# Two query blocks in one value product: a change in the heads stage of a two-model transformer kernel

## The chip, the cores and the metric

The kernel runs on one core of a Trainium2 chip. The metric is the device time of one execution in microseconds (us). The core has a matmul engine (PE, TensorE), a vector engine (DVE), a scalar engine (ACT), a general engine (POOL) and a DMA queue (SP). Each engine works through its own instructions in the order in which the program gives them, and engines wait for each other by semaphores. PE writes to PSUM, which has eight banks of 512 fp32 columns in each partition; DVE and ACT read it out into the working memory (SBUF).

## The reference

Two networks run one after the other. The second has a convolution layer and an attention layer, each with a mixture of experts behind it. The change is in the attention layer's heads: 8 heads, 1024 tokens and 16 meta tokens ahead of them (1040 keys), query blocks of 128, a causal mask, all in fp32.

```python
def causal_block_attention(q_nope, q_rope, k_nope, k_rope, v):
    ...
        s = (jnp.einsum('bqhd,bkhd->bhqk', qn_b, k_nope)
             + jnp.einsum('bqhd,bkd->bhqk', qr_b, k_rope)).astype(jnp.float32) * scale
        s = jnp.where(kpos[None, :] <= qpos[:, None], s, -jnp.inf)
        p = jax.nn.softmax(s, axis=-1).astype(v.dtype)
        return jnp.einsum('bhqk,bkhd->bqhd', p, v)
```

Here q_nope and q_rope are products of a latent of 384 columns with w_uq, and k_nope and v are products of a latent of 256 columns with w_ukv. What comes after, unchanged, is the output product w_o, a router, 64 experts in fp32 and a last norm.

## The kernel before

The function `heads` does the eight heads as four pairs j, both heads h of a pair together. A pair begins with twelve `job`s (queries and keys out of the latents, into the four score banks `s_ps`), then goes through eight query blocks n = 0 to 7. Block n is the i-th block of tokens with i = 7 - n, so the first has all 1040 keys (nine key tiles: eight of 128 and the meta tile, number NB), and each one after it has 128 keys, one tile, less: 912, 784, 656, 528, 400, 272, 144.

The work of one block is a chain over three engines:

- PE, `score`: for both heads the products with k_nope (L2886), then those with k_rope (L2892). The first of them wait until the exponentials of both heads of the block before are done (`exped`), because the two heads' scores fill all of `s_ps`; for the last two blocks, which write to another part of the banks, they wait for the block two back.
- DVE, `biggest`: mask, maximum and its negative, head 0 and then head 1; ACT, `exponentials` (L2974, L2978): head 0 and head 1; DVE, `norms` (L3073, L3075): reciprocal of the sum and scaling of the probabilities `pr`.
- PE, `turn`: transposes of the key tiles of `pr`, in groups of up to four tiles, into one of the two banks of `t_ps` (L2910); ACT, `evacuate`: the group's copy to `pT` (L2990).
- PE, `mix`: one product of 128 columns for each key tile, values `vv` by `pT`, summed in a bank of `o_ps` for each head (L2920); DVE, `output`: its copy to `oT` (L3082).

The order is written out by hand. On PE, block n's k_nope products come first, then the first two groups of turns of block n-1 (`turn_ahead`), then block n's k_rope products, and then `mix_and_turn(n-1)`: the mixes of block n-1, each group followed by the turn two groups on. On ACT, `evacuate` of block n-1's head 0 stands ahead of block n's exponentials of head 0, and `evacuate` of head 1 ahead of those of head 1 (in blocks with few tiles one of its groups also ahead of head 0's).

The values `vv` of a pair are products of 256 columns (both heads), two key tiles to a group, in `t_ps` (L2862). Group 0 stands ahead of block 0's scores, groups 1 to 4 between block 0's and block 1's scores. DVE copies them out (`values_out`), ACT one of them.

In the trace every fp32 product shows as two records on PE: the 352 mix products of the stage are 704 records. The order lists below count products.

Of the kernel before, what the change touches and what calls it, by code (L numbers as in the profile page):

```python
# [11 lines left out]
P = 128  # L12
# [3 lines left out]
SEQ = 1024  # L16
# [2693 lines left out]
def heads(nc, D, pre, arena, cq, ckv, kr, oT, next_loads):  # L2710

    QT, CT = QR // P, KVR // P
    with Phase(nc, "hd") as ph:
# [12 lines left out]
        qr = carve(SEQ)  # L2726
# [3 lines left out]
        pT = carve(2, NB + 1, P)  # L2730
# [22 lines left out]
        V_TILES = [(0, 1), (2, 3), (4, 5), (6, 7), (NB,)]  # L2753
        NV = len(V_TILES)
        units = list(range(NB - 1, -1, -1))

# [21 lines left out]
        def tiles_of(i):  # L2778

            tiles = [(s, META + P * s) for s in range(i + 1)] + [(NB, 0)]  # L2780
            return [tiles[a:a + 4] for a in range(0, len(tiles), 4)]
# [4 lines left out]
        AHEAD = 2  # L2786

# [10 lines left out]
        def values_copy(g):  # L2798
            tiles = V_TILES[g]
            r = META if tiles[0] == NB else P  # L2800
            return (vv[0:r, tiles[0]:tiles[-1] + 1].rearrange("p s a b -> p (s a b)"), t_ps[0:r, g % 2, 0:2 * VD * len(tiles)])

        with nc.Block() as block:
# [29 lines left out]
            def _(pe):  # L2833
# [21 lines left out]
                def values(j, g):  # L2855
                    if g >= 2:
                        own, count = values_taken(j, g - 2)
                        pe.wait_ge(own, count)
                    for a, tile in enumerate(V_TILES[g]):
                        at = 0 if tile == NB else META + P * tile  # L2860
                        for k in range(CT):
                            last = mm(t_ps[:, g % 2, 2 * VD * a:2 * VD * a + 2 * VD], ckv[:, k, at:at + P],  # L2862
# [4 lines left out]
                def score(j, n, between=lambda: None):  # L2867
# [27 lines left out]
                def turn(j, n, h, g):  # L2895
# [3 lines left out]
                    if n == 0 and h == 0 and g == 0:  # L2899
                        if j == 0:  # L2900
                            pe.wait_ge(id_done, 2)
                        for last_group in (1, NV - 1):
                            own, count = values_taken(j, last_group)
                            pe.wait_ge(own, count)
                    q = NQ * j + quads_before(n, h) + g
                    if q >= 2:

                        pe.wait_ge(turned_out, q - 1)
                    for a, (s, at) in enumerate(tiles_of(i)[g]):
                        last = nc.tensor.transpose(t_ps[:, q % 2, P * a:P * a + P], pr[:, h, u % 2, at:at + P], ident[:])  # L2910
                    last.then_inc(turned, 1)

                def mix(j, n, h, g):
                    i, u = units[n], NB * j + n
# [3 lines left out]
                    end = len(tiles_of(i)) - 1  # L2918
                    for a, (s, at) in enumerate(tiles_of(i)[g]):
                        last = mm(o_ps[:, h, 0:P], vv[:, s, h], pT[:, h, 4 * g + a], start=(g == 0 and a == 0),  # L2920
                                  stop=(g == end and a == len(tiles_of(i)[g]) - 1))
                    if g == end:
                        last.then_inc(mixed, 1)
# [6 lines left out]
                def mix_and_turn(j, n):  # L2930
# [1425 lines left out]
```

## Time and profile before

| what | us |
|---|---|
| time, median of 3 runs | 2758.47 |
| lowest and highest | 2757.05, 2759.87 |
| span of the profiled execution | 2760.1 |
| heads stage, first product to last copy | 1704.5 to 2077.8 |
| pair 0, from group 0 of its values to the same place in pair 1 | 1728.75 to 1821.69 |
| the same from pair 1 to pair 2 | 1821.69 to 1913.87 |
| first output product behind the heads | 2079.31 |
| first expert load behind the heads issued | 2079.86 |

The span is from the first to the last instruction of one execution; the profile gives no other time of that execution. It is 1.6 us above the median. The heads stage is about a seventh of the span. In the timeline view, a row is a run of like instructions of an engine: its start, its length (records overlap, so the next row can start before the end), the line, what is written from what, the count, and in brackets how long the engine sat idle before it and which engine ended that. The starts of following rows give the pace.

### The profile page before, as it was taken

What the parts mean: (1) busy time and instruction counts of PE and PEld (TensorE: products, weight loads), DVE (VectorE), ACT (ScalarE), POOL (GpSimd) and SP (SyncE); (2) the same over time, 40 slices, a digit from 0 to 9 for tenths busy, and PEclk for the clock granted to TensorE, in tenths of its full rate; (3) what the DMA queues carried; (4) which work ended last, traced back from release to release, by engine and by line L of the source; (5) the groups of instructions that cost most, each with busy time, mean ns of one, the idle gap of its engine ahead of it and who ended that gap; (6) DMA issues with size and microseconds to landing.
All of it is one profiled execution on the core that took longest, in us unless ns stands there. A gap on an engine that the chain in (4) does not pass through costs nothing. (4 is left out here: it accounts for less than half of the span.)

```text
span 2760.1 us, 39501 instructions
## 1 busy us (share of the span) xinstructions
PE 2466.4 (89%) x16330; PEld 1535.8 (56%) x16330; DVE 1066.0 (39%) x2180; ACT 541.8 (20%) x1226; POOL 342.3 (12%) x365
## 2 busy tenths in 40 slices
PE   9999988898999998987777899999999989777776
PEld 5444567547888655554444455766674555444443
DVE  3473654666555653211111154445545431111113
ACT  1312455210000011111111141322331111111112
POOL 3321002400000211111111100000003111111110
PEclk9999999999999999999999999999999999999998
DMA  3111010230113136999999970000113499999998
GB/s 118 35 38 53 5 48 5 79 114 34 43 46 119 71 135 246 420 424 425 425 425 426 405 304 24 17 25 8 52 45 137 159 401 425 425 425 426 425 424 341
DMA packets 88726, 566.06 MB, mean 205 GB/s; under 512 B 19408, under 2 KB 19568, under 8 KB 59344
## 3 DMA queue, kind: packets, MB, share of 16 engines
q1 hardware_dynamic: 63504, 506.86, 45.1%
q0 software_dynamic: 20144, 38.79, 3.7%
q10 hardware_dynamic: 4896, 17.83, 1.6%
q8 instruction: 133, 2.18, 0.3%
q14 instruction: 49, 0.40, 0.0%
HBM read 529.06 MB, written 65.01 MB: 215 GB/s over the span
## 5 line engine op out<-in xcount | busy, mean ns | idle before, releaser
L3249 PE MATMUL ex__h_ps<-all__arena,ex__xT 128*64 128x256 f32 x3392 | 406.8, 395 | 108.1 <-DMA all__arena<-in_w_up_t 84.0
L3249 PEld LDWEIGHTS ex__h_ps<-all__arena,ex__xT 128*64 128x64 f32 x3392 | 249.7, 142 | 277.2 <-DMA all__arena<-in_w_up_t 123.3
L3300 DVE COPY ex__ysb<-ex__y_ps 128x512 f32<-128x512 f32 x64 | 44.3, 692 | 493.0 <-PE ex__y_ps L3269 483.0
L3269 PE MATMUL ex__y_ps<-b__w,ex__hT 128*64 128x512 f32 x640 | 146.8, 600 | 27.7 <-issue 27.7
L3429 POOL DMA_INDIRECT b__rows<-s_hn,mo__queue x60 | 60.6, 1010 | 746.0 <-PE ex__x_ps L3242 746.0
L3291 DVE TENSOR_TENSOR ex__hs<-ex__sg,ex__h_ps 128x256 f32<-128x256 f32 x64 | 27.0, 421 | 305.4 <-PE ex__h_ps L3249 305.4
L2534 PE MATMUL cm__acc<-all__arena,cw__w 128*128 128x260 f32 x576 | 136.0, 386 | 2.6 <-PEq L84 2.3
L2534 PE MATMUL cm__acc<-all__arena,cm__sums 128*128 128x260 f32 x576 | 134.3, 383 | 0.0
L2534 PEld LDWEIGHTS cm__acc<-all__arena,cw__w 128*128 128x128 f32 x576 | 110.4, 192 | 20.4 <-issue 3.3
L2534 PEld LDWEIGHTS cm__acc<-all__arena,cm__sums 128*128 128x128 f32 x576 | 109.5, 190 | 17.2 <-issue 0.3
L3282 ACT COPY ex__xT<-ex__x_ps 128x512 f32<-128x512 f32 x64 | 37.4, 585 | 381.0 <-PE ex__x_ps L3242 381.0
L3269 PEld LDWEIGHTS ex__y_ps<-b__w,ex__hT 128*64 128x64 f32 x640 | 48.8, 138 | 105.3 <-issue 102.8
L2920 PE MATMUL hd__o<-all__arena 128*128 128x128 f32 x704 | 96.4, 282 | 6.4 <-ACT all__arena L2990 6.4
L2920 PEld LDWEIGHTS hd__o<-all__arena 128*128 128x128 f32 x704 | 85.0, 191 | 21.5 <-ACT all__arena L2990 14.9
L3249 PE MATMUL ex__h_ps<-mo__wx,ex__xT 128*64 128x256 f32 x704 | 80.8, 382 | 15.0 <-DMA mo__wx<-in_w_gate_t 8.9
L1955 POOL MEMSET mo__ident<- 128x128 f32 x2 | 0.4, 204 | 735.5 <-POOLq L84 735.5
L2075 PE MATMUL pb__acc<-b__w,all__arena 128*128 128x512 f32 x192 | 87.9, 603 | 1.8 <-PEq L84 1.8
L3297 ACT COPY ex__ysb<-ex__y_ps 128x512 f32<-128x512 f32 x64 | 37.5, 586 | 258.1 <-PE ex__y_ps L3269 250.4
L374 PE MATMUL fr__acc<-X__xT,fr__w 128*128 128x512 f32 x192 | 85.3, 594 | 0.0
L3242 PE MATMUL ex__x_ps<-mo__ident,b__rows 128*128 128x128 f32 x512 | 75.7, 292 | 8.6 <-PEq L84 8.6
L3242 PEld LDWEIGHTS ex__x_ps<-mo__ident,b__rows 128*128 128x128 f32 x512 | 63.2, 195 | 34.0 <-issue 34.0
L3434 POOL DMA_INDIRECT s_ys<-ex__ysb,mo__queue x64 | 64.3, 1005 | 110.0 <-DVE ex__ysb L3300 92.9
(550 smaller groups left out, 4111.2 us busy)
## 6 DMA issues: line engine op xcount, KB each, us to landing
all__arena<-in_w_up_t SPq DMA_DIRECT2D x62, 2048.0 KB, 44.1
all__arena<-in_w_gate_t SPq DMA_DIRECT2D x40, 2048.0 KB, 43.2
b__w<-in_w_down_t SPq DMA_DIRECT2D x40, 2048.0 KB, 44.6
mo__wx<-in_w_gate_t SPq DMA_DIRECT2D x22, 2048.0 KB, 44.0
all__arena<-in_w_down_t SPq DMA_DIRECT2D x22, 1024.0 KB, 38.8
mo__wx<-in_w_down_t SPq DMA_DIRECT2D x20, 1024.0 KB, 44.2
all__arena<-s_ys SPq DMA_DIRECT2D x15, 1024.0 KB, 11.3
cw__w<-in_conv_w_in_t SPq DMA_DIRECT2D x24, 512.0 KB, 4.5
```

Of the source, the lines that this page charges most:

```text
L374: last = mm(acc[:, bank], weight[:, k], moving(k), start=(first and k == 0), stop=(k == HKT - 1), skip_group_check=not first)
L2075: last = mm(acc[:, bank], weight[:, k], moving[:, k], start=(first and k == 0), stop=(last_here and k == HK - 1), skip_group_check=not first)
L2534: last = nc.tensor.matmul(bank(u, x), weight(k), moving(k, c), start=(k == 0), stop=(k == HK - 1))
L2920: last = mm(o_ps[:, h, 0:P], vv[:, s, h], pT[:, h, 4 * g + a], start=(g == 0 and a == 0), stop=(g == end and a == len(tiles_of(i)[g]) - 1))
L3242: last = nc.tensor.transpose(x_ps[:, k // 4, P * (k % 4):P * (k % 4) + P], xe[:, b, k::KT], ident[:])
L3249: last = nc.tensor.matmul(h_ps[half, c, DE * b:DE * b + DE], xT[:, b, k, half], slots[c][:, n, k], start=(k == 0), stop=(k == KT - 1))
L3269: last = nc.tensor.matmul(y_ps[half, c], hT[:, b, k, half], rows[k][:, n, 512 * c:512 * c + 512], start=(k == 0), stop=(k == 1))
L3282: return nc.scalar.copy(xT[:, b, 0:4].rearrange("p k q -> p (k q)"), x_ps[:, 0])
L3297: return nc.scalar.copy(ysb[:, b, 0:512], y_ps[:, 0])
L3300: return nc.vector.tensor_copy(ysb[:, b, 512:], y_ps[:, 1])
L3429: g.indirect_dma_start(xe[:, p % 2], None, hn_dram[:, :], bass.IndirectOffsetOnAxis(ap=queue[:, 0, p:p + 1], axis=0), bounds_check=T - 1, ...
L3434: g.indirect_dma_start(y_rows[:, :], bass.IndirectOffsetOnAxis(ap=queue[:, 1, p:p + 1], axis=0), ysb[:, p % 2], None, bounds_check=2 * T - ...
```

## The change

Blocks are taken in pairs m: block 2m (one key tile more) and block 2m+1. `pT` becomes twice as wide and holds, for each key tile, the two blocks' probabilities side by side; `mix` makes one product of 256 columns for each key tile that the two blocks share, and one of 128 columns for the tile that only block 2m has. Head 0's mixes of a pair of blocks stand in the step of block 2m+1, head 1's in the step of block 2m+2; after block 7 both heads' follow each other. A step's turns alternate with them (`turns_and_mixes`). The step of block 0 has no mixes; in their place, behind its first turn, stand the products of the last group of values (tiles 6 and 7), which stood ahead of block 1's scores. The meta tile comes first among the key tiles. `qr` moves from the shared arena to a tile of its own.

```diff
-        V_TILES = [(0, 1), (2, 3), (4, 5), (6, 7), (NB,)]
+        V_TILES = [(0, 1), (2, 3), (4, 5), (NB,), (6, 7)]
...
                 def values(j, g):
-                    if g >= 2:
+                    if g == LATE_V:
+                        pe.wait_ge(turned_out, NQ * j + BEFORE_LATE_V - 1)
+                    elif g >= 2:
...
                     if i == NB - 1:
-                        if j:
-                            pe.wait_ge(oout, 2 * u)
...
+                    if local < 2:
+                        own, count = values_taken(j, 2 + local)
+                        pe.wait_ge(own, count)
+                    elif local == BEFORE_LATE_V:
+                        pe.wait_ge(turned_out, q)
+                    elif local == BEFORE_LATE_V + 1:
+                        own, count = values_taken(j, LATE_V)
+                        pe.wait_ge(own, count)
+                    else:
                         pe.wait_ge(turned_out, q - 1)
...
+                def mix(j, m, h, g):
+                    n = 2 * m + 1
+                    i, pair = units[n], NM * j + m
...
                     pe.wait_ge(turned_out, NQ * j + quads_before(n, h) + g + 1)
-                    if u >= 1 and g == 0:
-                        pe.wait_ge(oout, 2 * (u - 1) + h + 1)
+                    if pair >= 1 and g == 0:
+                        pe.wait_ge(oout, 2 * (pair - 1) + h + 1)
                     for a, (s, at) in enumerate(tiles_of(i)[g]):
+                        mm(mixed_pair(h), vv[:, s, h], pT[:, h, 4 * g + a], start=(g == 0 and a == 0), stop=False)
+                    if g == QUADS[n] - 1:
+                        mm(mixed_pair(h)[:, P:2 * P], vv[:, i + 1, h], pT[:, h, i + 2, P:2 * P], start=False, stop=True,
+                           ).then_inc(mixed, 1)
...
+                def turns_and_mixes(j, n):
+                    turns = groups_of(n)[AHEAD:]
+                    m, h = (n - 1) // 2 if n % 2 else n // 2 - 1, 0 if n % 2 else 1
+                    if m < 0:
+                        turn(j, n, *turns[0])
+                        values(j, LATE_V)
+                        for group in turns[1:]:
+                            turn(j, n, *group)
+                        return
+                    for g in range(QUADS[2 * m + 1]):
+                        mix(j, m, h, g)
+                        if g < len(turns):
+                            turn(j, n, *turns[g])
...
                 def evacuate(j, n, h, quads):
-                    if u >= 1 and 0 in quads:
-                        act.wait_ge(mixed, 2 * (u - 1) + h + 1)
+                    if n % 2 == 0 and pair >= 1 and 0 in quads:
+                        act.wait_ge(mixed, 2 * (pair - 1) + h + 1)
...
-                        ahead = 1 if units[n - 1] < 4 else 0
+                        ahead = 1 if units[n - 1] < 4 and n % 2 == 0 else 0
...
                         biggest(j, n)
+                        if n == 1:
+                            values_out(j, LATE_V)
                         norms(j, n)
-                        output(j, n - 1)
+                        if n >= 2:
+                            output(j, n // 2 - 1, n % 2)
```

PE in the first pair, from block 0's k_rope scores to block 1's (`hd__t` is `t_ps`, `hd__s` is `s_ps`); before:

```order
L2862 MATMUL hd__t<-lt__wkv,lt__ckv 128x256 x14
L2886 MATMUL hd__s<-all__arena 128x512 x2
L2886 MATMUL hd__s<-all__arena 128x400 x2
L2910 MATMUL hd__t<-hd__ident,all__arena 128x128 x8
L2892 MATMUL hd__s<-lt__kr,all__arena 128x512 x2
L2892 MATMUL hd__s<-lt__kr,all__arena 128x400 x2
```

And after:

```order
L2881 MATMUL hd__t<-lt__wkv,lt__ckv 128x256 x10
L2903 MATMUL hd__s<-all__arena 128x512 x2
L2903 MATMUL hd__s<-all__arena 128x400 x2
L2933 MATMUL hd__t<-hd__ident,all__arena 128x128 x8
L2909 MATMUL hd__s<-lt__kr,hd__qr 128x512 x2
L2909 MATMUL hd__s<-lt__kr,hd__qr 128x400 x2
L2933 MATMUL hd__t<-hd__ident,all__arena 128x128
L2881 MATMUL hd__t<-lt__wkv,lt__ckv 128x256 x4
L2933 MATMUL hd__t<-hd__ident,all__arena 128x128 x9
```

Four value products have left the place ahead of block 1's scores (14 become 10) and stand behind them between turns, where a row of four mixes stood.

PE in the first pair, the step of block 1 behind the k_rope scores of block 2 up to block 3's first scores (`hd__o` is `o_ps`); before:

```order
L2920 MATMUL hd__o<-all__arena 128x128 x4
L2910 MATMUL hd__t<-hd__ident,all__arena 128x128 x4
L2920 MATMUL hd__o<-all__arena 128x128 x4
L2910 MATMUL hd__t<-hd__ident,all__arena 128x128 x4
L2920 MATMUL hd__o<-all__arena 128x128 x8
L2886 MATMUL hd__s<-all__arena 128x512 x2
L2886 MATMUL hd__s<-all__arena 128x144 x2
```

And after:

```order
L2947 MATMUL hd__o<-all__arena 128x256 x4
L2933 MATMUL hd__t<-hd__ident,all__arena 128x128 x4
L2947 MATMUL hd__o<-all__arena 128x256 x4
L2949 MATMUL hd__o<-all__arena 128x128
L2933 MATMUL hd__t<-hd__ident,all__arena 128x128 x4
L2903 MATMUL hd__s<-all__arena 128x512 x2
L2903 MATMUL hd__s<-all__arena 128x144 x2
```

The second of the two turns had eight mixes of 128 columns ahead of it and eight behind it. It now has eight of 256 columns and one of 128 ahead of it, and stands right ahead of block 3's scores.

DVE in the first pair, between block 1's last negated maximum and its norms; before:

```order
L3064 TENSOR_SCALAR hd__nm<-hd__mx 128x1
L3073 RECIPROCAL hd__rl<-hd__ls 128x1
L3075 TENSOR_SCALAR all__arena<-all__arena,hd__rl 128x912
L3073 RECIPROCAL hd__rl<-hd__ls 128x1
L3075 TENSOR_SCALAR all__arena<-all__arena,hd__rl 128x912
```

And after:

```order
L3101 TENSOR_SCALAR hd__nm<-hd__mx 128x1
L3083 COPY all__arena<-hd__t 128x512
L3110 RECIPROCAL hd__rl<-hd__ls 128x1
L3112 TENSOR_SCALAR all__arena<-all__arena,hd__rl 128x912
L3110 RECIPROCAL hd__rl<-hd__ls 128x1
```

The copy of the last value group (128x512) has moved to between block 1's maxima and its norms.

## Rows read from the trace of the kernel before

**Rows 1.** The page: its first line, and the mixes' weight loads (busy us, mean ns)

```profile
span 2760.1 us, 39501 instructions
...
L2920 PEld LDWEIGHTS hd__o<-all__arena 128*128 128x128 f32 x704 | 85.0, 191 | 21.5 <-ACT all__arena L2990 14.9
```

**Rows 2.** Stretches of one pair, of the experts: us, busy PE, PEld, DVE, ACT, POOL, clock, DMA

```profile
1798.00:1890.00 92.00, 89.96 (x473) 61.91 (x472) 46.42 (x121) 26.12 (x65) 0.00 (x0) 1.00 0.06 19
2300.00:2700.00 400.00, 319.91 (x2286) 183.47 (x2282) 46.54 (x78) 46.93 (x103) 50.44 (x50) 0.98 1.01 425
```

**Rows 3.** Timeline of PE in the heads: pair 0, and pair 1's values

```profile
1744.01 3.33 PE L2886 MATMUL hd__s<-all__arena 128*128 128x512 f32 x8 [0.48 <-ACT all__arena L2974]
...
1749.87 1.16 PE L2920 MATMUL hd__o<-all__arena 128*128 128x128 f32 x8
...
1754.29 0.27 PE L2910 MATMUL hd__t<-hd__ident,all__arena 128*128 128x128 f32 x1
...
1755.93 2.90 PE L2886 MATMUL hd__s<-all__arena 128*128 128x512 f32 x8 [0.25 <-ACT all__arena L2978]
...
1761.15 1.16 PE L2920 MATMUL hd__o<-all__arena 128*128 128x128 f32 x8
1762.14 0.60 PE L2910 MATMUL hd__t<-hd__ident,all__arena 128*128 128x128 f32 x4
1762.58 1.06 PE L2920 MATMUL hd__o<-all__arena 128*128 128x128 f32 x8
...
1764.33 2.05 PE L2920 MATMUL hd__o<-all__arena 128*128 128x128 f32 x16 [0.26 <-ACT all__arena L2990]
1766.22 2.37 PE L2886 MATMUL hd__s<-all__arena 128*128 128x512 f32 x8
...
1770.59 1.16 PE L2920 MATMUL hd__o<-all__arena 128*128 128x128 f32 x8
...
1775.20 2.23 PE L2886 MATMUL hd__s<-all__arena 128*128 128x512 f32 x8
...
1779.25 1.16 PE L2920 MATMUL hd__o<-all__arena 128*128 128x128 f32 x8
...
1783.39 1.51 PE L2886 MATMUL hd__s<-all__arena 128*128 128x400 f32 x4
...
1786.25 1.16 PE L2920 MATMUL hd__o<-all__arena 128*128 128x128 f32 x8
...
1789.79 1.08 PE L2886 MATMUL hd__s<-all__arena 128*128 128x272 f32 x4
...
1830.16 6.31 PE L2862 MATMUL hd__t<-lt__wkv,lt__ckv 128*128 128x256 f32 x28
1836.30 3.22 PE L2886 MATMUL hd__s<-all__arena 128*128 128x512 f32 x8
```

**Rows 4.** Timeline of ACT in the same stretch

```profile
1754.60 0.27 ACT L2990 COPY all__arena<-hd__t 128x128 f32<-128x128 f32 x1 [0.84 <-PE hd__t L2910]
1754.76 1.03 ACT L2978 ACTIVATE all__arena<-hd__s,hd__nm 128x912 f32<-128x912 f32 x1
...
1763.70 1.06 ACT L2990 COPY all__arena<-hd__t 128x512 f32<-128x512 f32 x2
1764.64 0.94 ACT L2978 ACTIVATE all__arena<-hd__s,hd__nm 128x784 f32<-128x784 f32 x1
...
1789.14 0.62 ACT L2978 ACTIVATE all__arena<-hd__s,hd__nm 128x400 f32<-128x400 f32 x1
...
1834.52 1.10 ACT L2974 ACTIVATE all__arena<-hd__s,hd__nm 128x1024 f32<-128x1024 f32 x1
```

**Rows 5.** Timeline of DVE in the same stretch

```profile
1741.28 0.68 DVE L3046 COPY all__arena<-hd__t 128x512 f32<-128x512 f32 x1
...
1753.07 0.15 DVE L3073 RECIPROCAL hd__rl<-hd__ls 128x1 f32<-128x1 f32 x1
...
1790.08 0.43 DVE L3075 TENSOR_SCALAR all__arena<-all__arena,hd__rl 128x400 f32<-128x400 f32 x1
```

More of the change, by code:

```diff
@@ L2778, in tiles_of @@
         def tiles_of(i):
-            tiles = [(s, META + P * s) for s in range(i + 1)] + [(NB, 0)]
+            tiles = [(NB, 0)] + [(s, META + P * s) for s in range(i + 1)]
             return [tiles[a:a + 4] for a in range(0, len(tiles), 4)]
@@ L2800, in values_copy @@
             r = META if tiles[0] == NB else P
[L2801 removed]
+            return (vv[0:r, tiles[0]:tiles[-1] + 1].rearrange("p s a b -> p (s a b)"), t_ps[0:r, V_BANK[g], 0:2 * VD * len(tiles)])
         with nc.Block() as block:
@@ L2901, in turn @@
                             pe.wait_ge(id_done, 2)
[L2902 to L2906, printed above, removed]
+                    local = quads_before(n, h) + g
+                    q = NQ * j + local
+                    if local < 2:
[7 more added lines that the diff above has]
+                    else:
@@ L2908, in turn @@
                         pe.wait_ge(turned_out, q - 1)
                     for a, (s, at) in enumerate(tiles_of(i)[g]):
-                        last = nc.tensor.transpose(t_ps[:, q % 2, P * a:P * a + P], pr[:, h, u % 2, at:at + P], ident[:])
+                        last = nc.tensor.transpose(turn_bank(q)[:, P * a:P * a + P], pr[:, h, u % 2, at:at + P], ident[:])
                     last.then_inc(turned, 1)
-                def mix(j, n, h, g):
-                    i, u = units[n], NB * j + n
+                def mix(j, m, h, g):
+                    n = 2 * m + 1
+                    i, pair = units[n], NM * j + m
+                    if m == 0 and h == 0 and g == 0:
+                        own, count = values_taken(j, 1)
+                        pe.wait_ge(own, count)
@@ L2928, in turn_ahead @@
                         turn(j, n, h, g)
-                def mix_and_turn(j, n):
-                    groups = groups_of(n)
-                    for x, (h, g) in enumerate(groups):
-                        mix(j, n, h, g)
-                        if x + AHEAD < len(groups):
-                            turn(j, n, *groups[x + AHEAD])
+                def turns_and_mixes(j, n):
[11 more added lines that the diff above has]
+                            turn(j, n, *turns[g])
                 for j in range(NPAIR):
@@ L2946, in _ @@
                     score(j, 0)
-                    for g in range(1, NV):
+                    for g in range(1, LATE_V):
                         values(j, g)
@@ L2958, in _ @@
                         turn_ahead(j, NB - 1)
-                    mix_and_turn(j, NB - 1)
+                    for h in range(2):
+                        for g in range(QUADS[NB - 1]):
+                            mix(j, NM - 1, h, g)
             @block.scalar
@@ L3076, in norms, with output @@
                                         ALU.mult).then_inc(normed, 1)
-                def output(j, n):
-                    i, u = units[n], NB * j + n
-                    for h in range(2):
-                        dve.wait_ge(mixed, 2 * u + h + 1)
-                        V.tensor_copy(oT[:, 2 * j + h, P * i:P * i + P], o_ps[:, h, 0:P]).then_inc(oout, 1)
+                def output(j, m, h):
+                    i, pair = units[2 * m + 1], NM * j + m
+                    dve.wait_ge(mixed, 2 * pair + h + 1)
+                    V.tensor_copy(oT[:, 2 * j + h, P * i:P * i + 2 * P], mixed_pair(h)).then_inc(oout, 1)
                 for j in range(NPAIR):
@@ L3092, in _ @@
                     biggest(j, 0)
-                    for g in range(2, NV):
+                    for g in range(2, LATE_V):
                         values_out(j, g)
@@ L3102, in _ @@
                             job_out(j + 1, n)
-                    output(j, NB - 1)
+                    for h in range(2):
+                        output(j, NM - 1, h)
 QUEUE_ROWS = SLOTS // P
```

29 lines of the change are left out of this document (18 added, 11 removed).

## The prediction

> **What bounds the kernel now.** I first looked at whether time won or lost in the heads reaches the end. In the timeline around the stage, the output product starts right behind the last copy of the heads, and the first expert load at the same place (the table of times has both); nothing behind the heads keeps a time of its own, so a microsecond in the heads counts as one at the end. Then I looked at who works there. In the stretch of one pair PE is busy for 89.96 of 92 us at a granted clock of 1.00, ACT for 26 and DVE for 46 [rows 2]. So PE bounds the heads, as long as its next piece of work is always ready. It waits for little: the mixes' weight loads sat idle for 14.9 us until ACT had copied their turns [rows 1], in all four pairs together.
>
> The timeline shows why it is so little [rows 3]. In block 1's step the last four turns begin at about 1763.47 (eight mix records of 0.111 us after 1762.58) and sixteen mix records come behind them. While those run, ACT makes two copies at 1763.70 and head 1's exponential at 1764.64 [rows 4], and block 3's scores can start at 1766.22 without a wait. So the second half of the mixes is the cover under which the chain "last turn, copy, exponential of head 1, next scores" runs. ACT is idle most of the time; what counts is when it is given its work, since head 1's exponential stands behind the copies of head 1's turns on its queue, and the next scores need that exponential.
>
> **The change part by part: the products.** Sixteen 128-column records take 1.89 us from 1764.33 to 1766.22, of which about 0.1 is the start after a wait: 0.111 each. The turns have the same pace: four in 0.44, from 1762.14 to 1762.58. Twenty-eight 256-column records take 6.14 from 1830.16 to 1836.30; I take 0.216 each, again with about 0.1 for the start [rows 3]. So a record of 256 columns saves 2 x 0.111 - 0.216 = 0.006 us against two of 128. A pair had 176 records, 19.5 us; now it has 80 wide and 16 narrow ones, 17.3 + 1.8 = 19.1. The products give 0.4 us a pair, and the ends of their price (0.213, by the same rows with a longer start, to 0.222, two narrow ones) make that 0.7 to 0. The doubling of width, by itself, is worth next to nothing.
>
> The trace has 191 ns for each weight load of the mixes [rows 1], more than the 0.111 us at which the narrow records follow each other, so loads run beside other loads and products and do not set the pace. The Trainium skill speaks for the change at this point: its page "TensorE: Matmul & The Clock Gate", section "Back-to-back issue gap", says that in a stream of weight loads and matmuls both set the spacing, with about 81 ns sustained at 128 columns against about 56 for an isolated one. By it a narrow record of two passes would take 0.162 us, and halving their number would save several microseconds a pair; the trace does not agree, with 0.111.
>
> **The steps.** I walk each step from the first record behind the k_rope scores (time 0) to the next scores. Prices: from the start of the last turn's record to the copy 0.31 (1754.29 to 1754.60); a copy of four tiles holds ACT for 0.47 (two of them, 1763.70 to 1764.64), one of fewer about 0.1 less per tile; from the start of head 1's exponential of 912 keys to the next scores 1.17 (1754.76 to 1755.93), and with fewer keys less by the rows' lengths (1.03 at 912, 0.94 at 784, 0.62 at 400) [rows 3, 4], so 1.08 at 784, about 0.97 at 656 and 0.86 at 528. ACT now writes `pT` in pieces of 128 columns; no row shows such a copy; I take it at nothing, as the number of elements stays, and allow 0.1 a copy at the other end.
>
> Block 1: start 0.1, eight wide records 1.73, four turns 0.44, eight wide 1.73, two narrow 0.22, four turns 0.44: PE is done at 4.66. The last turn starts at 4.55, is copied from 4.86, the exponential starts at 5.33, and the scores at 6.41, with 0.1 for their start 6.51. Before it was 5.07 (1761.15 to 1766.22). **+1.44.**
>
> Block 2 has the same mixes, of head 1, and three tiles in its last turn. Here ACT's copies of head 1's turns write where those mixes read, and wait for the last of them (new order, old wait): mixes done at 4.22, first copy at 4.42, second at 4.89, exponential at 5.26, scores at 6.33 against 4.61 (1770.59 to 1775.20). **+1.72.**
>
> Block 3: its mixes are four and two tiles wide, its turns four and two. Done at 3.57, last copy at 3.77, exponential at 4.03, scores at 4.99 against 4.14 (1779.25 to 1783.39). **+0.85.**
>
> Block 4: the next scores wait for the block two back, so they start at 3.50 instead of 3.54 (1786.25 to 1789.79). But behind them stand turns of both heads, and head 1's need its norm: copies from 3.59 (after the mixes), exponential from 4.21, done at about 4.9, then DVE's reciprocal, 0.43 of scaling [rows 5] and the hand-overs: 5.6, where PE comes at 4.86. **+0.7.** Blocks 5 and 6 wait for DVE as before; I count nothing for them up to the last scores.
>
> Block 0: behind its first turn (0.2) come the eight moved value records until 1.94, then four turns until 2.38. The next turn needs the bank of those values, so it waits for DVE's copy, which stands behind both heads' maxima, done at 3.20 (1753.07), and takes 0.68 [rows 3, 5]: 3.93. Turned at 4.37, copied from 4.57, the one-tile copy, exponential at 5.19, scores at 6.36 against 6.06 (1749.87 to 1755.93). **+0.30.** Behind the waiting turn on PE stand the next turn and all scores.
>
> Ahead of block 1's scores the moved values leave 20 records instead of 28. In pair 0 nothing comes of it: those scores already wait 0.48 us for the exponentials at 1744.01 [rows 3]. In pairs 1 to 3 PE would be done at 1834.54, but head 1's exponential starts at 1834.52 and lets the scores go about 1.24 later; with the start 1835.86 against 1836.30 [rows 3, 4]: **-0.44** each. So 1.75 us of products lose a place where they covered this wait, and get one where they cover another.
>
> The end of a pair: the mixes carried over. Before, block 6 and 7 have 20 narrow records there, 2.2 us; after, head 1 of the third pair of blocks and both heads of the fourth have 16 wide and 6 narrow, 4.1. **+1.9**; in the last pair a turn waits for about as long instead. This is not new work, it is what is missing in the steps before.
>
> Cheap or free edits: the wait on `oout` ahead of the meta scores goes, where twelve jobs had long covered it; DVE copies 256 columns once for 128 twice, off the path; the meta tile's place and `qr`'s address change no instruction count. The loads on SP that wait for the last values are issued some 8 us later, for weights needed one and a half pairs on.
>
> **Sum.** 0.30 + 1.44 + 1.72 + 0.85 + 0.7 + 1.9 = 6.9 a pair, four times 27.6, less 3 x 0.44: **+26 us**. The span read here is 2760.1, 1.6 above the median of 2758.47 [rows 1]; I add the sum to the median: 2785. With the prices' ends (products 0.4 a pair either way, strided copies up to 0.1 for some ten copies a pair on the path, 0.2 in each of five steps), 2778 to 2793.
>
> **The rivals.** *The waits go.* If mixes one block late found ACT always ahead and PE stayed the bound, the 14.9 us of waiting and the 0.4 a pair would go: 2742. For it: each mix's own copy is now long done. Against it: that price holds only if head 1's exponential is done when PE is, and it decides where the last turn stands; with two turns at the end of a step, each step of blocks 1 to 3 has at least copy and exponential, 1.3 to 1.8 us, uncovered. Chance 0.06.
>
> *Loads set the pace of wide records.* If they followed each other at the load's 0.191 us, 320 of them would save 0.025 each, 8 us, of which the steps keep most: 2777. Against it: 0.219 in the values, with the same loads. Chance 0.06.
>
> *The clock.* PE would be idle for some 10 us of 98 in a pair where it was idle for two. In the experts, busy for 320 of 400 us, the mean clock was 0.98 [rows 2], so 4% of the time at 1.2 GHz. The same here costs up to half of 15 us: 2792. The skill's same page, in "What's actually happening", has the clock follow recent activity; the row of a pair before the change shows 1.00. Chance 0.07.
>
> That the change does not do what it says I leave out: the order shows the wide products.
>
> **How the numbers follow.** The forecast has 0.81, the rivals 0.06, 0.06 and 0.07. About 0.2% (5.5 us) is what a measurement here can tell from no change. Faster 0.06, from the first rival; same 0.03, where it holds in part and eats most of the sum; slower 0.91. The range, 2773 to 2793, takes in the forecast's bounds, the second rival and the clock.
>
> **What would show it.** In the changed profile a pair should take about 99 us instead of 92; PE should wait 1.3 to 1.9 us ahead of the scores of blocks 2 to 5, for the exponential (L3014 of the new file), and 1.2 ahead of block 1's in pairs 1 to 3; in block 0's step about 1.5 for DVE's copy; the wide records should follow each other at 0.216. It is wrong if PE reaches the scores of blocks 3 and 4 without a wait, or if ACT's copies no longer stand ahead of head 1's exponential.

## The result, and the profile of the changed kernel

| what | before | after |
|---|---|---|
| time, median (runs; lowest to highest), us | 2758.29 (4; 2757.05 to 2759.87) | 2798.19 (4; 2793.79 to 2800.41) |
| ratio after to before, 95% interval | | 1.0136 [1.0121, 1.0152] |
| profiled execution: time, span | span 2760.1 | 2799.07, span 2797.2 |
| pair 0, first value product to the same place in the next | 92.94 | 101.71 |
| pair 1 | 92.18 | 101.71 |
| pair 2 | 92.20 | 100.38 |
| pair 3, up to the first output product | 73.24 | 80.16 |
| the four pairs | 350.56 | 383.96 |

The change makes the kernel 40 us slower. The forecast was 2785 with a range up to 2793: the direction was right, the size 13 us too small, and the time lies 5 us outside the range. Between the two profiled executions the span grows by 37.1 us: 33.4 in the heads (383.96 less 350.56), 2.3 ahead of them (the first value product at 1731.01 instead of 1728.75, in code that nothing changed), 2.1 in the output product behind them, and 0.7 comes back later. The medians are 39.9 us apart; the profiled execution of the kernel before had a span 1.6 us above that kernel's median, and the rest of this difference is not placed.

First the waits of PE in the heads, longest sum first: the tile and line that waited, the engine, tile and line that ended the wait, the sum, the number of waits and the longest.

```profile
PE hd__s L2903 <- ACT all__arena L3014: 24.1, 16, 1.7
PE hd__t L2933 <- DVE all__arena L3083: 5.8, 4, 1.4
PE hd__s L2903 <- ACT all__arena L3010: 5.3, 4, 2.2
PE hd__t L2933 <- DVE all__arena L3112: 4.3, 9, 1.1
```

The scores now wait 24.1 us for head 1's exponential (L3014), in 16 places, four a pair. Four turns wait 1.45 us each for DVE's copy of the last value group (L3083), and block 1's scores wait for an exponential in all four pairs (L3010). In both kernels one line is block 0's exponential (L2974, now L3010) and one that of all later blocks (L2978, now L3014), each for both heads; the scores wait for head 1's, the later of the two. Before, PE's largest sum of waits in the heads was this:

```profile
PE hd__o L2920 <- ACT all__arena L2990: 6.4, 20, 0.4
```

The 14.9 us of [rows 1] are idle time of the weight loads, not of PE. The timeline of PE shows the steps, as [rows 3] did for the kernel before:

```profile
1752.30 1.89 PE L2881 MATMUL hd__t<-lt__wkv,lt__ckv 128*128 128x256 f32 x8
1754.02 0.60 PE L2933 MATMUL hd__t<-hd__ident,all__arena 128*128 128x128 f32 x4
1756.07 0.77 PE L2933 MATMUL hd__t<-hd__ident,all__arena 128*128 128x128 f32 x5 [1.45 <-DVE all__arena L3083]
1758.58 4.60 PE L2903 MATMUL hd__s<-all__arena 128*128 128x512 f32 x8 [1.75 <-ACT all__arena L3014]
...
1765.50 1.99 PE L2947 MATMUL hd__o<-all__arena 128*128 128x256 f32 x8
1767.33 0.60 PE L2933 MATMUL hd__t<-hd__ident,all__arena 128*128 128x128 f32 x4
1767.77 1.89 PE L2947 MATMUL hd__o<-all__arena 128*128 128x256 f32 x8
1769.50 0.38 PE L2949 MATMUL hd__o<-all__arena 128*128 128x128 f32 x2
1769.72 0.60 PE L2933 MATMUL hd__t<-hd__ident,all__arena 128*128 128x128 f32 x4
1771.90 2.47 PE L2903 MATMUL hd__s<-all__arena 128*128 128x512 f32 x8 [1.58 <-ACT all__arena L3014]
...
1782.61 2.33 PE L2903 MATMUL hd__s<-all__arena 128*128 128x512 f32 x8 [1.53 <-ACT all__arena L3014]
...
1791.66 1.61 PE L2903 MATMUL hd__s<-all__arena 128*128 128x400 f32 x4 [1.16 <-ACT all__arena L3014]
...
1800.23 0.65 PE L2933 MATMUL hd__t<-hd__ident,all__arena 128*128 128x128 f32 x4 [0.63 <-DVE all__arena L3112]
...
1846.80 3.33 PE L2903 MATMUL hd__s<-all__arena 128*128 128x512 f32 x8 [1.03 <-ACT all__arena L3010]
...
1859.12 5.59 PE L2903 MATMUL hd__s<-all__arena 128*128 128x512 f32 x8 [1.75 <-ACT all__arena L3014]
```

And ACT in the step of block 1, beside [rows 4]:

```profile
1768.05 0.57 ACT L3027 COPY all__arena<-hd__t 128x512 f32<-128x512 f32 x1
1770.35 0.59 ACT L3027 COPY all__arena<-hd__t 128x512 f32<-128x512 f32 x1 [1.73 <-PE hd__t L2933]
1770.84 0.92 ACT L3014 ACTIVATE all__arena<-hd__s,hd__nm 128x784 f32<-128x784 f32 x1
```

In this step eight wide records take 1.83 us from 1765.50 to 1767.33, which is 0.1 and eight times 0.216. The last four turns begin at 1769.72, their copy at 1770.35, head 1's exponential at 1770.84, and block 3's scores at 1771.90, after a wait of 1.58. This is the chain that the prediction walked, with 6.40 us from 1765.50 to 1771.90 where it had 6.51.

What it did not have stands in two rows. Block 2's first scores, eight records (four of 512 columns and four of 272; the view names the first form), start at 1758.58, and their next row starts 4.44 us later (1763.02); in pair 1 they hold PE for 5.59. Before, the same eight records took 2.73 (1755.93 to the next row, [rows 3] gives 2.90 with the overlap). The granted clock in those stretches (columns as in [rows 2]; pairs 0 to 3):

```profile
1758.50:1763.00 4.50, 4.42 (x8) 2.27 (x9) 0.86 (x2) 0.03 (x1) 0.00 (x0) 0.62 0.01 5
1859.00:1864.50 5.50, 5.38 (x8) 2.75 (x9) 0.86 (x2) 0.07 (x1) 0.00 (x0) 0.50 0.01 4
1960.80:1965.10 4.30, 4.27 (x8) 2.22 (x9) 0.86 (x2) 0.00 (x0) 0.00 (x0) 0.63 0.00 0
2061.20:2064.00 2.80, 2.79 (x9) 1.64 (x10) 0.84 (x2) 0.00 (x0) 0.00 (x0) 1.00 0.00 0
```

And in the same place of pair 0 of the kernel before:

```profile
1755.90:1758.60 2.70, 2.67 (x8) 1.58 (x9) 1.25 (x4) 0.00 (x0) 0.00 (x0) 1.00 0.00 0
```

TensorE ran at the lower of its two levels (0.50, 1.2 GHz) through the whole of this row in pair 1, for part of it in pairs 0 and 2, and at 2.4 GHz in pair 3.

### The profile page after: what moved, and what is told of

It is laid out like the page before. It is cut to its first block and busy times, and to the rows that moved or that the text cites. A ratio compares the mean times of both kernels' runs of the same rounds, so it can differ in the third digit from the quotient of the medians.

```text
span 2797.2 us, 38759 instructions
## 1 busy us (share of the span) xinstructions
PE 2478.4 (89%) x16010; PEld 1527.8 (55%) x16010; DVE 1062.5 (38%) x2148; ACT 543.9 (19%) x1226; POOL 345.1 (12%) x365
## 3 DMA queue, kind: packets, MB, share of 16 engines
q8 instruction: 130, 2.13, 0.3%
## 5 line engine op out<-in xcount | busy, mean ns | idle before, releaser
L2903 PE MATMUL hd__s<-all__arena 128*128 128x512 f32 (+4 forms) x208 | 78.3, 517 | 29.4 <-ACT all__arena L3014 24.1
L2947 PE MATMUL hd__o<-all__arena 128*128 128x256 f32 x320 | 79.5, 387 | 0.0
```

The lines of the kernel that those rows point to most:

```text
L2903: mm(bank, qn[:, h, rows], kn[:, h, a:a + cols], start=True, stop=False)
L2947: mm(mixed_pair(h), vv[:, s, h], pT[:, h, 4 * g + a], start=(g == 0 and a == 0), stop=False)
```

## The experiments

A "pair" below is as in the table above. The steps are compared by the time from one block's scores to the next block's: the step of block n is the time from the scores of block n+1 to those of block n+2. A clock that fell shows as a longer row of scores; each kernel has one profiled execution, so how often it fell is counted over the four pairs of one execution. The first theory was that head 1's exponential, which stands behind the copies of head 1's turns on ACT's queue, makes the waits, as the prediction says, and that these waits then pull the clock down. The rivals: that the lower clock comes from the wide products themselves or from something else in the new order, and that the moved values, not the mixes, cost the time.

### Head 1's exponential first

```diff
                         ahead = 1 if units[n - 1] < 4 and n % 2 == 0 else 0
+                        between = 1 if n == 1 or (n % 2 == 0 and not ahead) else 0
...
-                        evacuate(j, n - 1, 1, range(ahead, QUADS[n - 1]))
+                        evacuate(j, n - 1, 1, range(ahead, ahead + between))
...
+                        evacuate(j, n - 1, 1, range(ahead + between, QUADS[n - 1]))
```

> The changed kernel, but on ACT head 1's exponential of a block stands ahead of the copies of the other block's head 1 (one copy may still go ahead of it in the steps of blocks 0, 1 and 3, where ACT is idle then). Theory (the chain: last turn, copy, head 1's exponential, next scores): the waits ahead of the scores of blocks 2 to 5, 24.1 us in the changed kernel, all but go; step 1 takes 4.7 us instead of 6.4, step 2 4.6 instead of 6.2, step 0 about 4.5 to 5 instead of 6.3; a pair takes 91 to 92 us instead of 100.4 to 101.7 and the kernel 2751 to 2760, about the kernel before. Rival 1 (wide products or ACT's copies in pieces of 128 columns are what costs): steps shorten by less than half, 2780 or more. Rival 2 (the clock by itself): it falls as before, and some 6 us of the gain stay away, 2758 to 2766.

Measured: 2759.08 (10 runs) against 2760.83 (13 runs), ratio 0.9995 [0.9985, 1.0005]. Wide products and moved values stay, and the loss is gone. The pairs take 92.45, 91.27, 91.27 and 71.63, in sum 3.9 less than before the change. Head 1's exponential no longer holds any scores up, and block 2's scores take 2.67 to 2.68 us in all pairs. PE's timeline:

```profile
1759.15 0.77 PE L2933 MATMUL hd__t<-hd__ident,all__arena 128*128 128x128 f32 x5 [1.44 <-DVE all__arena L3085]
1759.76 2.84 PE L2903 MATMUL hd__s<-all__arena 128*128 128x512 f32 x8
1762.43 1.04 PE L2933 MATMUL hd__t<-hd__ident,all__arena 128*128 128x128 f32 x8
...
1769.14 0.60 PE L2933 MATMUL hd__t<-hd__ident,all__arena 128*128 128x128 f32 x4
1769.57 2.37 PE L2903 MATMUL hd__s<-all__arena 128*128 128x512 f32 x8
```

The turn still waits 1.44 us for DVE's copy, but the scores behind it start without a wait and at full clock. In block 1's step the scores follow the turns directly (1769.14 to 1769.57). So the waits come from ACT's order, neither from the width of the products nor from the place of the values; and one wait of 1.44 alone did not bring the clock down. The time lies in the second rival's range too; the rows of block 2's scores, at full clock in all pairs, decide against it.

### Filling PE's idle time with useless products

Six products of 128 columns ahead of the turn that waits for DVE's copy, and seven ahead of block 2's scores, into columns of `o_ps` that hold nothing yet. They compute nothing that is used.

```diff
+                def idle_products(count):
+                    for _ in range(count):
+                        mm(o_ps[:, 0, P:2 * P], ident[:], ident[:], start=True, stop=True)
...
-                        for group in turns[1:]:
+                        turn(j, n, *turns[1])
+                        idle_products(6)
+                        for group in turns[2:]:
                             turn(j, n, *group)
+                        idle_products(7)
```

> The changed kernel with useless products added in the step of block 0: six of 128 columns ahead of the turn that waits for DVE's copy, seven at the step's end, ahead of block 2's scores (into columns of o_ps that nothing reads). They fit into the waits of 1.45 and 1.75 us, so nothing is delayed. Theory (the clock follows PE's idle time there): block 2's first scores take 2.7 us at full clock in all four pairs, where they took 4.4, 5.4, 4.3 and 2.7; the kernel gets faster by 5 to 9 us although it does more, 2789 to 2793. Rival (the clock's fall comes from something else, as the other stretches' low clock): those scores still take over 4 us in some pairs, time 2796 to 2801.

Measured: 2789.03 (4 runs), ratio 1.0106 [1.0089, 1.0123], against 1.0136 for the changed kernel without them. Block 2's scores take 2.73 to 2.74 us in all four pairs. On PE:

```profile
1752.48 1.50 PE L2959 MATMUL hd__o<-hd__ident 128*128 128x128 f32 x12
1754.09 0.77 PE L2933 MATMUL hd__t<-hd__ident,all__arena 128*128 128x128 f32 x5
1754.69 1.73 PE L2959 MATMUL hd__o<-hd__ident 128*128 128x128 f32 x14
1756.60 2.90 PE L2903 MATMUL hd__s<-all__arena 128*128 128x512 f32 x8 [0.18 <-ACT all__arena L3021]
1759.34 1.04 PE L2933 MATMUL hd__t<-hd__ident,all__arena 128*128 128x128 f32 x8
```

The two waits are filled (12 and 14 records), the steps have the length they had, and the scores run at full clock. The four pairs take 377.64 us: 27.1 more than before the change, and 6.3 less than in the changed kernel. These 6.3 us are the price of the clock (6.1 in the steps of block 1, which begin with those rows, 0.2 at the start of the output product), and 27.1 is what the order itself costs. More work on PE made the kernel faster: in the ratio by 0.0030, about 8 us, with intervals that barely overlap.

Two more kernels filled only one of the two waits. Against the kernel above, the first, with the seven products alone:

```diff
-                        idle_products(6)
```

> The changed kernel with only the seven useless products ahead of block 2's scores. If the clock falls by the two waits of block 0's step together, filling one of them is enough: block 2's first scores take 2.7 us in all pairs. If the first wait alone is enough for it, they still take 4 to 5.4 us in some pairs.

And the second, with the six alone:

```diff
-                        idle_products(7)
```

> The changed kernel with only the six useless products ahead of the turn that waits for DVE's copy. If the two waits together are needed, block 2's first scores take 2.7 us in all pairs; if the second wait alone is enough, 4 to 5.4 us in some pairs.

Measured: 2792.85 and 2792.43, one run each. With the seven alone, the wait of 1.44 is left, and block 2's scores take 2.73 to 2.74 in all pairs. With the six alone, the wait of 1.75 is left, and they take 4.44 in pair 0 and 2.73 to 2.74 in pairs 1 to 3. Where both waits stood the clock fell in three pairs of four (in the kernel of the next section in all four); behind the first alone it fell in none (nor in the kernel with head 1's exponential first), behind the second alone in one. So the two together bring it down most often, but not always: in pair 3 of the changed kernel both stand as in the others, and it did not fall.

The kernel with the seven alone also shows a fall at another place, ahead of both waits. In pair 0 block 1's scores follow a wait of 2.21 us and take 4.86 instead of 3.16, at a granted clock of 0.65:

```profile
1743.08 5.02 PE L2903 MATMUL hd__s<-all__arena 128*128 128x512 f32 x8 [2.21 <-ACT all__arena L3016]
```

Six of these kernels have this wait in pair 0, and the clock fell behind it in two (here and in the next section), so a single wait of 2.21 can be enough.

### Two narrow products in place of each wide one

```diff
-                        mm(mixed_pair(h), vv[:, s, h], pT[:, h, 4 * g + a], start=(g == 0 and a == 0), stop=False)
+                        for half in range(2):
+                            cols = slice(P * half, P * half + P)
+                            mm(mixed_pair(h)[:, cols], vv[:, s, h], pT[:, h, 4 * g + a, cols],
+                               start=(g == 0 and a == 0 and half == 0), stop=False)
```

> The changed kernel with two products of 128 columns in the place of each of 256: order, waits and copies as changed, only the width undone. Theory (the width is worth 0.006 us a record): each step of blocks 1 to 6 gets longer by at most 0.1 us, 2 us in all, 2797 to 2803. Rival 1 (weight loads make narrow products dear): longer by 10 us or more. Rival 2 (the wide product is what costs): faster by several microseconds.

Measured: 2800.06 (4 runs), ratio 1.0143 [1.0123, 1.0163]; the interval holds that of the changed kernel. The steps of blocks 2 to 5, with 16, 12, 12 and 8 wide records, are 0.12, 0.09, 0.09 and 0.06 us longer, 0.0075 a record (the prediction had 0.006). The clock fell behind block 0's step in all four pairs (4.43, 5.39, 5.39 and 5.38 us for block 2's scores), and in pair 0 for block 1's scores as well (4.86). The doubled width is worth next to nothing by itself, and the lower clock does not need it.

### The last values back in their place

```diff
...
-                    if g == LATE_V:
-                        pe.wait_ge(turned_out, NQ * j + BEFORE_LATE_V - 1)
-                    elif g >= 2:
+                    if g >= 2:
...
-                        values(j, LATE_V)
...
-                    for g in range(1, LATE_V):
+                    for g in range(1, NV):
                         values(j, g)
...
```

> The changed kernel with the last group of values back ahead of block 1's scores. Theory: ahead of block 1's scores PE has 0.44 us more to do in pairs 1 to 3; step 0 has no wait for DVE's copy and takes about 5.1 us instead of 6.3, but with one idle stretch of some 3.5 us in it, so the clock falls in every pair (2 to 2.9 us each); together 2795 to 2801, no better than the changed kernel. Rival (moving the values is the dear part of the change): 2785 or less.

Measured: 2798.78 (4 runs), ratio 1.0136 [1.0119, 1.0153], the same as the changed kernel. From block 1's scores to block 2's it takes 10.98 us in pair 0 and 10.88 in the others (12.31 in the changed kernel), but from block 0's to block 1's 12.09 instead of 11.16 in pairs 1 to 3, and the clock falls in all four pairs (5.39, 4.43, 5.39, 4.43). PE waits here for ACT, twice in a row:

```profile
1751.36 1.34 PE L2926 MATMUL hd__t<-hd__ident,all__arena 128*128 128x128 f32 x9
1754.78 0.33 PE L2926 MATMUL hd__t<-hd__ident,all__arena 128*128 128x128 f32 x1 [2.08 <-ACT all__arena L3019]
1756.48 5.60 PE L2901 MATMUL hd__s<-all__arena 128*128 128x512 f32 x8 [1.37 <-ACT all__arena L3006]
```

So moving the values back takes nothing off the time as it was run: they fill one place and bare another. At full clock it would: the clock's falls make the steps of block 1 longer by 9.0 us here (6.1 in the changed kernel), and without them, by this working, the four pairs would take 374.8 us, 2.8 less than with the useless products. So by this estimate some 3 of the 27.1 us of the order belong to the moved values.

With both edits together, this one and head 1's exponential first:

> The kernel with head 1's exponential first, and with the last value group back ahead of block 1's scores as well. Theory: without the values in it, the step of block 0 still takes some 4.5 us, which DVE's maxima and the exponential set, of which PE is idle about 3 in one stretch; ahead of block 1's scores PE has 0.4 us more in pairs 1 to 3. A pair is 0.3 to 0.5 us longer than in the kernel with head 1's exponential first (91.3), and if that idle stretch is enough for the clock to fall, 1.5 to 2.9 us more. Rival (the moved values cost time also there): pairs of 90.5 or less.

Measured: 2768.0, beside 2762.31 for the kernel before on that chip, one run. Pairs of 95.48, 93.66, 92.10 and 72.49; the scores of block 2 took 5.39 and 4.29 us in pairs 0 and 1 and 2.74 in the others. With the clock's share off (3.0 and 1.6 us, by the steps of block 1), pairs 0 to 2 take 92.1 to 92.5, as before the change, and pairs 1 to 3 are 0.8 longer than with head 1's exponential first alone (0.3 to 0.5 was expected). So with this order on ACT, too, the clock fell where the step of block 0 has nothing on PE but its turns, in two pairs of four, and the moved values are worth their place.

### Useful work into the waits that are left

With head 1's exponential first, PE still waited for block 0's exponential ahead of block 1's scores (5.3 us in all) and for DVE's copy (5.8). Six records of 512 columns in the row of jobs, the queries of head 0 for tokens 0 to 511, are not needed before block 4. They become two halves, six records of 256 columns each, in free columns of `o_ps`, one in each of the two waits, and DVE copies them to their place in `qn`.

```diff
-        jobs = ([("qr", 0, c) for c in range(2)] + [("qn", h, c) for h in range(2) for c in range(2)]
+        jobs = ([("qr", 0, c) for c in range(2)] + [("qn", 0, 1), ("qn", 1, 0), ("qn", 1, 1)]
...
+                def spare(j, c):
...
+                    for k in range(QT):
+                        last = mm(o_ps[:, c, 2 * P:4 * P], wq[:, j % 2, k, 0],
+                                  cq[:, k, META + 2 * P * c:META + 2 * P * c + 2 * P], start=(k == 0), stop=(k == QT - 1))
+                    last.then_inc(spare_done, 1)
...
```

> The kernel with head 1's exponential first, and with useful work in the waits that remain: the query products of head 0 for tokens 0 to 511, which only blocks 4 to 7 need, leave the row of jobs and are made in two halves of 256 columns, one ahead of block 1's scores, one in the step of block 0 (into banks of o_ps that are free there). Theory (what is left of the waits is 1.0 and 1.4 us a pair, and PE is the bound elsewhere): the jobs get 2.6 us shorter, the two places grow by 0.1 to 0.5; a pair takes 89 to 89.5 us instead of 91.3, the kernel 2749 to 2754. Rival (the products push DVE's copy or the scores back as much as they save): 2757 to 2762.

Measured: 2749.39 (5 runs) against 2762.31 (9 runs), ratio 0.9954 [0.9941, 0.9968]: faster than both kernels. The pairs take 89.89, 88.72, 88.70 and 71.65, in sum 11.6 less than before the change, and no block's scores ran below full clock. (The shorter row of jobs of pair 0 stands ahead of these four pairs and is not in the sum.) The kernel before with these two edits, ACT's order and the query products, was not run, so how much of the 11.6 belongs to the wide products is open.

### The output stage

Behind the heads, from the first output product to the 33rd record, the kernel before took 15.5 us and the changed one 17.65. The timelines of both (PE's output products, DVE's first weight sum, POOL's select):

```profile
2079.31 8.80 PE L2075 MATMUL pb__acc<-b__w,all__arena 128*128 128x512 f32 x16 [1.83 <-PEq L84]
2079.55 0.29 POOL L1959 TENSOR_SCALAR_AFFINE_SELECT mo__ident<-mo__ident 128x128 f32<-128x128 f32 x1
2079.58 2.40 DVE L2276 TENSOR_TENSOR mo__wx<-b__w 128x2048 f32<-128x2048 f32 x1 [1.78 <-PEq L84]
...
2087.95 7.03 PE L2075 MATMUL pb__acc<-mo__wx,all__arena 128*128 128x512 f32 x16
...
2094.82 3.60 PE L2075 MATMUL pb__acc<-b__w,all__arena 128*128 128x512 f32 x8
```

```profile
2114.72 2.29 DVE L2276 TENSOR_TENSOR mo__wx<-b__w 128x2048 f32<-128x2048 f32 x1 [1.42 <-PEq L84]
...
2114.97 7.11 PE L2075 MATMUL pb__acc<-b__w,all__arena 128*128 128x512 f32 x16 [2.14 <-PEq L84]
2115.03 2.13 POOL L1959 TENSOR_SCALAR_AFFINE_SELECT mo__ident<-mo__ident 128x128 f32<-128x128 f32 x1
...
2123.98 8.80 PE L2075 MATMUL pb__acc<-mo__wx,all__arena 128*128 128x512 f32 x16 [1.91 <-POOL all__arena L1968]
...
2132.62 3.60 PE L2075 MATMUL pb__acc<-b__w,all__arena 128*128 128x512 f32 x8
```

In both kernels one of the two groups of 16 records takes 8.6 us at a granted clock of 0.80, and the other about 7.0 at 1.00. What is new is PE's wait of 1.91 us for POOL (L1968): POOL's select of 128x128 took 2.13 us instead of 0.29, and its sums behind it came 1.7 us later. Before, the select began 0.03 us ahead of DVE's sum; after, 0.31 behind it, and it ends 0.15 us behind the end of that sum. The kernel with the useful work in the waits has the same (2.12 for the select, 17.8 for the 32 records). There I put DVE's sum behind the select:

```diff
+                if layer == 1:
+                    dve.wait_ge(const_done, 4)
```

In the two expectations that follow, e6 is the kernel with the useful work in the waits, and e9 the same with DVE's sum held back:

> This is the kernel of e6 with one wait more: in the output stage of the first layer, VectorE's first weight sum starts behind GpSimd's select. Theory (GpSimd's select is slowed by the vector operation that runs beside it, 2.13 us against 0.29, and TensorE's wait of 1.9 to 2.1 us for GpSimd in the output stage comes from that): the select takes about 0.29 us again, the first 32 output records take 15.5 to 16 us instead of 17.8, and the kernel comes out 1 to 2 us faster than e6, ratio 0.9945 to 0.9950. Rival (VectorE's later start costs as much, or the select is slow for another reason): the records stay at 17 us or more, and the ratio is that of e6, 0.9954.

> The kernel of e6 once more, on the chip of e9, so that the two are compared against the same runs of the kernel before: ratio 0.994 to 0.997.

```profile
2060.73 7.11 PE L2075 MATMUL pb__acc<-b__w,all__arena 128*128 128x512 f32 x16 [1.97 <-PEq L84]
2060.97 0.29 POOL L1959 TENSOR_SCALAR_AFFINE_SELECT mo__ident<-mo__ident 128x128 f32<-128x128 f32 x1
...
2061.29 3.38 DVE L2278 TENSOR_TENSOR mo__wx<-b__w 128x2048 f32<-128x2048 f32 x1 [2.08 <-POOL pb__eps L1961]
...
2068.78 7.10 PE L2075 MATMUL pb__acc<-mo__wx,all__arena 128*128 128x512 f32 x16 [0.94 <-DVE b__rows L2291]
...
2071.86 2.63 DVE L2278 TENSOR_TENSOR mo__wx<-b__w,mo__wx 128x2048 f32<-128x2048 f32 x1
...
2072.31 2.34 POOL L1974 TENSOR_SCALAR_AFFINE_SELECT pb__up<-pb__up 128x128 f32<-128x128 f32 x1
...
2075.72 3.60 PE L2075 MATMUL pb__acc<-b__w,all__arena 128*128 128x512 f32 x8
```

Measured: the select takes 0.29 again, and the 32 records 14.99 us (2060.73 to 2075.72), 2.8 less than with the same kernel without the wait. Of these, 1.1 are PE's wait, now 0.94 for DVE instead of 2.08 for POOL; DVE's first two sums take 3.38 and 3.24 us there instead of 2.29 each. The other 1.7 are that neither group of records ran at a lower clock. That can't be credited to the edit: in the kernel with useless products neither group did so either, with a wait of 2.09 us for POOL in place (16.1 us). The next select (L1974), which took 0.29 before, now falls behind the start of a sum of 2.63 us and takes 2.34, where nobody waits for it. So it is shown that the wait for POOL comes from the order of select and sum. In the total nothing of it shows: 2746.83 and 2747.74 (5 runs each, 2760.07 for the kernel before), ratios 0.9951 [0.9937, 0.9964] and 0.9956 [0.9943, 0.9970]. Why DVE's sum begins 0.22 us behind POOL's first instruction of the stage in the changed kernel and in its variants without this edit, and 0.57 before, stays open.

## Why the prediction fell short

The steps held. With the clock kept up (the useless products), the heads cost 27.1 us more, where the sum of the prediction was 26.3. Its terms, each as the change from one block's scores to the next (us a pair, full clock):

| term | predicted | found |
|---|---|---|
| step of block 0 | +0.30 | +0.39 in pair 0, +0.50 |
| step of block 1 | +1.44 | +1.33 |
| step of block 2 | +1.72 | +1.73 |
| step of block 3 | +0.85 | +0.85 |
| step of block 4 (behind block 6's scores) | +0.7 | +1.01 |
| end of a pair | +1.9 | +1.7, last pair +1.8 |
| ahead of block 1's scores, pair 0 | 0 | 0 |
| the same, pairs 1 to 3 | -0.44 | -0.54 |

The statements on the profile held as well: PE waits 1.53 to 1.75 us for head 1's exponential ahead of the scores of blocks 2 to 4 and 1.16 ahead of block 5's (a little below the 1.3 that was written), 1.03 ahead of block 1's in pairs 1 to 3 (1.2 was written), 1.45 for DVE's copy, and the wide records follow each other at 0.216. The loads did not pace them, and ACT's copies in pieces of 128 columns cost next to nothing more: that of 1770.35 holds ACT for 0.49 us, priced at 0.47. A pair takes 98.8 to 100.0 us with the clock kept up (about 99 was written). The term that was most off is that of block 4, 0.7 for 1.01.

What failed are two steps that the sum put at nothing. **The clock** was a rival at 0.07, held unlikely because a pair before the change showed 1.00. That row said nothing on a pair in which the change itself makes PE idle. The prediction listed two waits in block 0's step, 1.5 and 1.3 to 1.9 us with a few turns between them; that was the place to look, and the clock fell right behind it, for 6.3 us in all. It belonged in the forecast, not among the rivals. That the rival's price, up to half of 15 us, is close to it is luck: it was the experts' share of time at the lower clock, spread over the whole stage, and what fell are three rows. The second step is the sentence that **"a microsecond in the heads counts as one at the end"**: behind the heads, POOL's select and DVE's sum came in the other order, and 2.1 us were added there.

One reading was wrong as well, without weight for the sum: the 14.9 us that the first rival would have won back are idle time of the weight loads; PE itself waited 6.4 us there, so 2742 was too low for that rival.

The order (27.1 us, forecast 26.3), the clock (6.3, forecast 0) and the output stage (2.1, forecast 0) make 35.5 us. With the clock kept up the ratio was 1.0106, about 29 us, which is inside the forecast's range. The ratio's interval, 0.0121 to 0.0152 of 2758.29, is 33.4 to 41.9 us and holds this sum; what the profiled execution has beyond it, 2.3 us ahead of the heads, lies in unchanged code and scatters (the first value product stands at 1726.82 to 1731.01 in the changed kernel and its variants with narrow and with useless products). What is left up to the 39.9 us between the medians is not explained.

The reason given for the waits was right: it is the place of head 1's exponential on ACT's queue, and moving that alone takes the whole loss back. The first rival, "the waits go", has its condition met only there: with PE fed in block 0's step too, the kernel comes out 11.6 us ahead in the heads, part of which may be due to those two edits alone. It takes another order on ACT and work for that step, which the change does not bring.

## What to carry to other kernels

When a product is taken out of a chain's cover, look at what stands behind the last copy on the copying engine's queue, and move what the next step waits for ahead of that copy. Where a change makes several waits of the matmul engine close together, count the clock in the forecast itself, at the first long row behind them. At the border to the next stage, compare which engine starts first there, not only when.

## What the runs showed of the hardware

TensorE's clock fell to 1.2 GHz in the middle of a busy stage, behind waits of 1.45 and 1.75 us with 0.76 us of turns between them, and came back within the row that followed or just behind it: up to 5.39 us for block 2's eight records of scores against 2.73. With both waits it fell in seven pairs of eight (the changed kernel and the one with narrow products), behind 1.75 alone in one of four, behind 1.44 alone in none of eight, and behind a single wait of 2.21 in two of six. The Trainium skill's page "TensorE: Matmul & The Clock Gate", section "What's actually happening", has the clock follow how busy the engine has lately been; that filling the waits with useless products kept it up agrees, 6.3 us of it.

A select of 128x128 on POOL took 2.12 to 2.34 us where a DVE sum with both operands in SBUF had begun shortly ahead of it, as at 2115.03 and 2072.31 above, and it ended about 0.15 us behind the sum. Where the select began ahead of the sum it took 0.29. The Trainium skill's page "SBUF — State Buffer", section "SBUF: two separate sides", says that of a DVE operation with two SBUF inputs and a POOL operation that reads SBUF, whichever starts first holds the shared port for its whole instruction and the other blocks; the traces agree. What it meant here is a shift of 0.3 us in who comes first, and a wait of 1.9 us on PE.
